# A two-layer hybrid decoder trunk: the second layer's weights loaded straight from f32, in pieces

## What was changed

The bf16 copies in DRAM and their 24 casts are gone. Layer 1's weights are loaded from the f32 inputs, cast on the way, in pieces of 256 columns, each group still as soon as its last use in layer 0 is over; Wout goes in four pieces too, for layer 0 right behind Win's groups at the start. In the first tile the attention scores of the current block come ahead of the v and zh projections, and ScalarE does its logs, decays and exponentials ahead of copying V and gh out of PSUM. For later tiles qk_cur(m, 1) stays where it was and qk_prev(g, 0) comes after the last zh projection.

```diff
--- before.py
+++ after.py
@@ -40,8 +40,6 @@
     c_cs = dt_in("c_cs", [n_tiles * 128, 64])
     out = nc.dram_tensor("out", [ROWS, D], F32, kind="ExternalOutput").ap()
     x1 = nc.dram_tensor("x1", [ROWS, D], F32, kind="Internal").ap()
-    w2 = nc.dram_tensor("w2", [D, IN_W], BF16, kind="Internal").ap()
-    wo2 = nc.dram_tensor("wo2", [2 * D, D], BF16, kind="Internal").ap()
     with ExitStack() as es:
         sb = lambda name, shape, dt: es.enter_context(nc.sbuf_tensor(name, shape, dt))
@@ -113,9 +111,11 @@
         d_const, d_lb, d_x, d_cs, d_xT, d_qaT, d_kT, d_knat = (sem("d_" + n) for n in ("const", "lb", "x", "cs", "xT", "qaT", "kT", "knat"))
-        d_OhT, d_OaT, d_xr, d_st, d_gp, d_gpre, d_cast = (sem("d_" + n) for n in ("OhT", "OaT", "xr", "st", "gp", "gpre", "cast"))
+        d_OhT, d_OaT, d_xr, d_st, d_gp, d_gpre = (sem("d_" + n) for n in ("OhT", "OaT", "xr", "st", "gp", "gpre"))
         GROUPS = {"qa": (CQA, 1024), "kv": (CKV, 256), "f": (CF, 1024), "q": (CQ, 1024), "za": (CZA, 1024), "v": (CV, 1024), "zh": (CZH, 1024)}
         d_w = [{n: sem("d_w%d%s" % (i, n)) for n in list(GROUPS) + ["o"]} for i in range(2)]
+
+        PIECES = [dict({n: 1 for n in GROUPS}, o=4), dict({n: GROUPS[n][1] // 256 for n in GROUPS}, o=4)]
         w_out_ok = sem("w_out_ok")
@@ -353,14 +353,14 @@
                 if g < N:
                     e.wait_ge(d_xT, 16 * (g + 1))
                     if new:
-                        e.wait_ge(d_w[l]["f"], 16)
+                        e.wait_ge(d_w[l]["f"], 16 * PIECES[l]["f"])
                     channels_out(g, 0, CF, p_f)
-                if m >= 0:
+                if m >= 1:
                     qk_cur(m, 1)
                 if g < N:
                     channels_out(g, 1, CF + 512, p_f)
                     if new:
...
                     channels_out(g, 2, CQ, p_q)
                 if m >= 0:
                     pv(m, 1)
@@ -371,34 +371,37 @@
                     scores(m, 1)
                 if g < N:
                     if new:
...
                     tokens_out(g, 4, CQA, 512, p_qa)
                     tokens_out(g, 5, CQA + 512, 512, p_qa)
                     if new:
...
                     tokens_out(g, 6, CKV, 256, p_kv)
                 if m >= 0:
                     hgrn_out(m, 0)
                     hgrn_kv(m, 0)
                 if g < N:
                     if new:
...
                     tokens_out(g, 7, CZA, 512, p_za)
                 if m >= 0:
                     hgrn_out(m, 1)
                     hgrn_kv(m, 1)
                 if g < N:
                     tokens_out(g, 8, CZA + 512, 512, p_za)
+                    if g == 0:
+                        qk_cur(g, 0)
+                        qk_cur(g, 1)
                     if new:
...
                     tokens_out(g, 9, CV, 512, p_v)
                     tokens_out(g, 10, CV + 512, 512, p_v)
                     if new:
...
                     tokens_out(g, 11, CZH, 512, p_zh)
+                    tokens_out(g, 12, CZH + 512, 512, p_zh)
                     if later(g):
                         qk_prev(g, 0)
-                    tokens_out(g, 12, CZH + 512, 512, p_zh)
                 if m >= 0:
                     if m % NT == 0:
                         e.wait_ge(w_out_ok, m // NT + 1)
@@ -420,11 +423,7 @@
                     if later(g):
                         qk_prev(g, 1)
                     y_part(Y1, 1, 12, 16)
-                elif g < N:
-                    qk_cur(g, 0)
-                    if later(g):
-                        qk_prev(g, 1)
-                else:
+                elif m >= 0:
                     Y1 = R[(15 * g + 14) % 4]
                     y_part(Y1, 1, 0, 8)
                     e.wait_ge(d_OhT, 16 * (m + 1))
@@ -475,7 +474,7 @@
                         e.wait_ge(p_za, 2 * g + h + 1)
                         e.wait_ge(e_O, 2 * m + h + 1) if m >= 0 else None
                         e.activation(out=ga[:, hs(h)], in_=R[(15 * g + 7 + h) % 4][:], func=AF.Silu).then_inc(c_ga, 1)
-                if g < N:
+                def values_and_output_gates():
                     for h in range(2):
                         e.wait_ge(p_v, 2 * g + h + 1)
                         e.wait_ge(e_kv, 2 * m + h + 1) if m >= 0 else None
@@ -522,6 +521,8 @@
                     e.wait_ge(e_z, m + 1)
                     e.wait_ge(e_Q, min(2 * g + 1 + h, 2 * N))
                     e.activation(out=yt[:, hs(h)], in_=R[(15 * g + 13 + h) % 4][:], func=AF.Square, accum_out=ssy[:, h:h + 1]).then_inc(e_ysq, 1)
+                if 0 < g < N:
+                    values_and_output_gates()
                 if g < N:
                     if later(g):
                         weights_prev(0)
@@ -543,7 +547,7 @@
         def dve(e):
             def fold_out(l):
-                e.wait_ge(d_w[l]["o"], 16)
+                e.wait_ge(d_w[l]["o"], 16 * PIECES[l]["o"])
                 for c in range(8):
                     ts = e.tensor_scalar_mul(out=Wout[:, c, :], in0=Wout[:, c, :], scalar1=ghead[:, l:l + 1])
                 ts.then_inc(w_out_ok, 1)
@@ -750,11 +754,17 @@
                 c0, n = GROUPS[name]
                 e.dma_start(out=dst, in_=w_in[0, :, c0:c0 + n].rearrange("(c p) n -> p c n", p=128)).then_inc(sem_, 16)
+            def out_weights(l, src):
+
+                for c0 in range(0, D, 256):
+                    e.dma_start(out=Wout[:, :, c0:c0 + 256], in_=src[:, c0:c0 + 256].rearrange("(c p) n -> p c n", p=128)).then_inc(d_w[l]["o"], 16)
+
             def weights(name, done, n):
                 c0, w = GROUPS[name]
                 e.wait_ge(done, n * NT)
-                e.dma_start(out=Win[:, :, c0:c0 + w], in_=w2[:, c0:c0 + w].rearrange("(c p) n -> p c n", p=128)).then_inc(d_w[1][name], 16)
+                for c in range(c0, c0 + w, 256):
+                    e.dma_start(out=Win[:, :, c:c + 256], in_=w_in[1, :, c:c + 256].rearrange("(c p) n -> p c n", p=128)).then_inc(d_w[1][name], 16)
             def queries(g, h):
                 e.wait_ge(e_Q, 2 * g + h + 1)
@@ -794,6 +804,7 @@
             for name in ("f", "q", "qa", "kv", "za", "v", "zh"):
                 c0, n = GROUPS[name]
                 cast_in(name, Win[:, :, c0:c0 + n], d_w[0][name])
+            out_weights(0, w_out[0])
             Tv = Tst[:].rearrange("p (a v) -> p a v", a=8)
             e.wait_ge(i_nh, 1)
             x_root(0)
@@ -801,17 +812,12 @@
                 m = g - 1
                 last = g == NT - 1 and NL > 1
                 if last:
-                    e.wait_ge(d_cast, 16 * 24)
                     weights("f", p_f, 2)
                     weights("q", p_q, 2)
                 if g + 1 < N:
                     x_root(g + 1)
                 if m >= 1:
                     y_root(m - 1)
-                if g == 1:
-
-                    e.wait_ge(d_xT, 16 * 2)
-                    e.dma_start(out=Wout[:], in_=w_out[0].rearrange("(c p) n -> p c n", p=128)).then_inc(d_w[0]["o"], 16)
                 qav = qa[:].rearrange("p (a t c) -> p a t c", a=16, t=2)
                 kk = [tk[:, i, :].rearrange("p (a c) -> p a c", a=2) for i in range(4)]
                 kdv = kdup[:].rearrange("p g u (t c) -> p g u t c", t=2)
@@ -839,15 +845,6 @@
                 if last:
                     weights("qa", p_qa, 2)
                     weights("kv", p_kv, 1)
-                if g < NT - 1 and NL > 1:
-
-                    per = -(-24 // (NT - 2))
-                    for k in range(max(0, (g - 1) * per), min(24, g * per)):
-                        if k < 16:
-                            e.dma_start(out=w2[k * 64:(k + 1) * 64, :], in_=w_in[1, k * 64:(k + 1) * 64, :]).then_inc(d_cast, 16)
-                        else:
-                            r = slice((k - 16) * 256, (k - 15) * 256)
-                            e.dma_start(out=wo2[r, :], in_=w_out[1, r, :]).then_inc(d_cast, 16)
                 if last:
                     weights("za", p_za, 2)
                 if m >= 1:
@@ -862,7 +859,7 @@
                     weights("zh", p_zh, 2)
                 if m == NT - 1 and NL > 1:
                     e.wait_ge(p_y, 2 * NT)
-                    e.dma_start(out=Wout[:], in_=wo2.rearrange("(c p) n -> p c n", p=128)).then_inc(d_w[1]["o"], 16)
+                    out_weights(1, w_out[1])
                 if g < N:
                     queries(g, 0)
                     queries(g, 1)
```

More of the change, by code:

```diff
@@ L362, in pe @@
                     if new:
-                        e.wait_ge(d_w[l]["q"], 16)
+                        e.wait_ge(d_w[l]["q"], 16 * PIECES[l]["q"])
                     channels_out(g, 2, CQ, p_q)
@@ L373, in pe @@
                     if new:
-                        e.wait_ge(d_w[l]["qa"], 16)
+                        e.wait_ge(d_w[l]["qa"], 16 * PIECES[l]["qa"])
                     tokens_out(g, 4, CQA, 512, p_qa)
@@ L377, in pe @@
                     if new:
-                        e.wait_ge(d_w[l]["kv"], 16)
+                        e.wait_ge(d_w[l]["kv"], 16 * PIECES[l]["kv"])
```

(11 more changed lines are left out.)

## The program it belongs to

```python
D_MODEL, BATCH, SEQ, DEPTH = 1024, 16, 2048, 2   # all inputs float32
def hybrid_layer(x, w_in, w_out, g_pre, g_post, lb, g_head, sinks):
    h = rms_norm(x, g_pre)
    proj = jnp.einsum('bsd,de->bse', h, w_in)            # w_in: 1024 x 6400
    q_h, f_h, i_h, z_h, q_a, k_a, v_a, z_a = jnp.split(proj, SPLIT_POINTS, axis=-1)
    o_h = hgrn2(q_h, f_h, i_h, lb)                       # 8 heads, 128 x 128 state, chunks of 64
    o_h = rms_norm(o_h, g_head).reshape(B, S, HG_WIDTH) * jax.nn.silu(z_h)
    q_a = rotary(q_a.reshape(B, S, 16, 64), pos)
    k_a = rotary(k_a.reshape(B, S, 2, 64), pos)
    o_a = sliding_window_attention(q_a, k_a, v_a, sinks) * jax.nn.silu(z_a)   # window 128
    y = jnp.einsum('bse,ed->bsd', jnp.concatenate([o_h, o_a], axis=-1), w_out)  # 2048 x 1024
    return x + rms_norm(y, g_post)
```

## Where the time went without the edit

| | |
|---|---|
| time, median of 3 runs | 2458.53 us (2454.97 to 2464.14) |
| the profiled execution | 2465.3 us, span of its slowest core (3) 2463.7 us |
| spans of the other cores | 2440.6 to 2458.1 us |
| mean granted clock, core 3 | 0.955 |
| TensorE (PE) busy | 2235.9 us, 91% of the span |
| DVE, ACT, POOL busy | 65%, 55%, 40% |
| software queue (GpSimd's) | 14720 packets, 51.91 MB, 11.2% of 16 engines |
| hardware queue (SyncE's) | 394656 packets, 193.23 MB, 35.4% |
| a group of Win, 1024 columns, from w_in (start) | median 60.6 us from issue to landing |
| the same from w2 | median 15.6 us |
| Wout from w_out, from wo2 | 36.1 us, 16.3 us |
| a cast w2<-w_in, 64 rows | median 8.9 us |

### Profiler output for the unedited kernel

One profiled execution on the slowest core, in us unless ns is written; L12 is line 12 of the kernel. 1 busy time (PEld: TensorE's weight loads), 2 busy tenths in 40 slices (PEclk: granted clock), 3 DMA queues, 4 the chain that ended last, 5 costly groups with the idle time before them and its releaser, 6 DMA issues.

```text
span 2463.7 us, 66704 instructions; the slowest of 8 cores (2440.6 to 2463.7 us)
## 1 busy us (share of the span) xinstructions
PE 2235.9 (91%) x19856; PEld 1323.6 (54%) x19856; DVE 1613.7 (65%) x4488; ACT 1361.2 (55%) x2804; POOL 974.8 (40%) x1639
## 2 busy tenths in 40 slices
PE   2569999898988999999997899999999999999996
PEld 1234555455554555655564555566556665566653
DVE  0245566666766766777765776777777777677776
ACT  1234546455564565566554565566655666556663
POOL 1124343434433434434452344444444444444443
PEclk9778789999999999999998999999999999999998
DMA  9774435555454345353457544333433333434332
GB/s 163 120 121 83 99 83 110 98 95 117 83 108 95 90 107 102 85 103 90 92 144 224 144 96 93 82 80 95 90 99 74 88 94 90 98 71 89 97 82 75
DMA packets 409726, 249.40 MB, mean 101 GB/s; under 512 B 370080, under 2 KB 371232, under 8 KB 408736
## 3 DMA queue, kind: packets, MB, share of 16 engines
q1 hardware_dynamic: 394656, 193.23, 35.4%
q0 software_dynamic: 14720, 51.91, 11.2%
HBM read 158.03 MB, written 50.86 MB: 85 GB/s over the span
## 4 chain that ended last, share of the span: by engine, by line
PE 69%; DMA 13%; issue 5%; DVE 4%; POOL 4%; ACT 2%; SPq 1%; another core or an unknown queue 1%; DVEq 0%; POOLq 0%; ACTq 0%
PE R L254 26%; PE R L262 18%; PE R L344 16%; DMA OhT<-O 8%; DMA qaT<-xn 2%; PE M L286 2%; DMA Wout<-w_out 1%; PE M L301 1%; PE M L273 1%; PE M L303 1%; DMA xT<-xn 1%; PE M L314 1%; SPq L199 1%; POOL rsh L831 1%
## 5 line engine op out<-in xcount | busy, mean ns | idle before, releaser
L254 PE MATMUL R<-Win,xT 128*128 128x512 bf16 (+1 forms) x4608 | 1010.1, 375 | 28.1 <-DMA Win<-w_in 28.1
L254 PEld LDWEIGHTS R<-Win,xT 128*128 128x128 bf16 x4608 | 441.5, 99 | 511.6 <-issue 97.4
L262 PE MATMUL R<-xT,Win 128*128 128x128 bf16 x8192 | 497.4, 221 | 45.8 <-DMA xT<-xn 42.8
L262 PEld LDWEIGHTS R<-xT,Win 128*128 128x128 bf16 x8192 | 467.9, 99 | 64.7 <-issue 63.2
L763 POOL TENSOR_TENSOR qt<-qs,Qb 128x256 bf16<-128x256 f32 x128 | 87.8, 686 | 716.8 <-ACT Qb L518 716.7
L344 PE MATMUL R<-Wout,OhT 128*128 128x512 bf16 x1024 | 274.8, 406 | 79.3 <-DMA OhT<-O 79.3
L344 PE MATMUL R<-Wout,OaT 128*128 128x512 bf16 x1024 | 253.4, 392 | 11.7 <-DVE Wout L548 11.7
L648 DVE TENSOR_TENSOR_SCAN Gb<-scm,Gb 128x520 f32<-128x520 bf16 x128 | 159.0, 1242 | 150.3 <-ACT Gb L507 150.3
L606 DVE TENSOR_TENSOR PTr<-PTr,prv 128x512 bf16<-128x512 bf16 x240 | 96.0, 421 | 226.3 <-ACT PTr L493 222.5
L473 ACT ACTIVATE Qb<-M 128x512 f32<-128x512 f32 x128 | 76.4, 597 | 257.1 <-PE M L329 242.2
L344 PEld LDWEIGHTS R<-Wout,OhT 128*128 128x128 bf16 x1024 | 98.1, 102 | 219.1 <-issue 131.1
(11 more groups left out here) (93 smaller groups left out, 3432.8 us busy)
## 6 DMA issues: line engine op xcount, KB each, us to landing
xt<-x SPq DMA_DIRECT2D x64, 512.0 KB, 4.3
xr<-x SPq DMA_DIRECT2D x64, 512.0 KB, 3.7
x<-xr SPq DMA_DIRECT2D x32, 512.0 KB, 3.2
out<-xr SPq DMA_DIRECT2D x32, 512.0 KB, 3.1
w<-w_in POOLq DMA_DIRECT2D x16, 800.0 KB, 8.9
Win<-w_in POOLq DMA_DIRECT2D x6, 2048.0 KB, 60.6
Win<-w POOLq DMA_DIRECT2D x6, 2048.0 KB, 15.6
Wout<-w_out POOLq DMA_DIRECT2D x1, 4096.0 KB, 36.1
```

What stands on the lines that cost most here:

```text
L254: mm = e.matmul(P_[:, 0:n], lhsT=xT[:, c, :], rhs=Win[:, c, c0:c0 + n], start=(c == 0), stop=(c == 7))
L262: mm = e.matmul(P_[:, a * 128:(a + 1) * 128], lhsT=Win[:, c, c0 + a * 128:c0 + (a + 1) * 128], rhs=xT[:, c, :], start=(c == 0), stop=(c == 7))
```

## A guess before measuring

The prediction took TensorE to bound a steady tile and summed 2458.5 - 85 (casts) - 15 (start) + 60 (change of layer) = 2418 us, with 8 in 10 between 2382 and 2450 us.

## Timing with the edit

Change in run time: -3.7%.

| | before | after |
|---|---|---|
| time, median | 2461.34 us (2454.97 to 2474.03, 4 runs) | 2372.08 us (2370.85 to 2407.62, 4 runs) |
| ratio | | 0.963, 95% interval 0.958 to 0.968 |
| profiled execution, span of its slowest core | 2463.7 us (core 3) | 2369.3 us (core 6) |

The change makes the kernel 89 us faster.

What follows compares the result with a forecast made beforehand.

Steps and rivals of the forecast that it cites:

- the casts in DRAM: First layer, iterations 1 to 28: casts beside the transposes cost most of 105 us lost against steady tiles; gain 85 us.
- The step that failed: Steady tiles: TensorE is the bound, with 34.18 us from one y part to the next; no gain counted there.
- The change of layer: Between the layers: loading weights from f32 costs 60 us: 40 stall, 15 output weights, 5 GpSimd issues.
- The length of the load: Change of layer: f32 groups, 98 us at the start, end near 1375 us, later with tile traffic; zh needed near 1346.
- 40 us of stall: Change of layer: estimated stall because the f32 weights land after zh needs them, near 1346 us.
- GpSimd's issues: Change of layer: some 20 more load issues of 0.9 us on GpSimd cost 5 us.
- The output weights: Change of layer: their load now needs some 36 us instead of 16.3, costing another 15 us.
- The start: First tiles: output weights queued behind Win land near 136 us, sharing queues with xT and qaT; gain 15 us.
- The low clock: First layer: some of the 105 us lost is low granted clock after the start, which may stay.
- The strongest way to be slower: Change of layer: short rows take twice as long per byte, delay O's transposes 25 us; cost 140, time 2498 us; slower 0.06.

## Afterwards

### Why the prediction came out too high

**The main cause of the gain** is that the casts in DRAM no longer stand beside the transposes of kT and OhT. Put back into the changed kernel they cost 89 us (iterations 2 to 25: 898.1 us against 808.8). The forecast had 85 us for them. The reason behind it also held: with the same casts issued where nothing waits for a transpose, the old kernel took 2367.6 us instead of 2445.4 on the slowest of cores 0 to 3, 78 us less on one chip. In the kernel before TensorE waited 46.5 us for OhT between 420 and 1040 us, in the one after not at all. So it is the place of the casts that cost, and not that they were there: moving them was worth as much as the whole change (2357.8 against 2363.5 us, median of cores 0 to 3, on two chips).

With the casts put back OhT landed after 6.8 us instead of 3.1, while a cast of 64 rows of w_in was 7.0 us in flight (medians of core 1, 600 to 1000 us). On the arbitration of the DMA engines, the Trainium skill, page "DMA: Bandwidth & Descriptors", section "Queues, rings and completion order", says that an engine goes round its queues and changes from one to the next only between packets. By that rule a transpose beside a cast is slowed and not shut out, and these times agree.

**The step that failed** is the first one: that a steady tile is bound by TensorE alone and so is left as it is. The forecast took 34.18 us for every steady tile on both sides, and did not price the one line of the diff that acts in every tile, the score matmuls qk_prev(g, 0) moved from between the two zh projections to behind them. In the kernel before TensorE had been waiting about 0.3 us in each tile for VectorE's mask ahead of the second attention group (core 3, 1420 to 2040 us: total us, times, longest):

```profile
PE M L301 <- DVE PTr L600: 4.9, 17, 0.6
```

That mask ends a chain of 14.15 us over ScalarE and VectorE that starts when ScalarE may copy out the second zh half. The two score matmuls held this up by some 0.4 us; ScalarE reads their result only after it has copied that half, so behind zh they cost nothing. The steady tile fell from 34.2 to 33.75 us. With that one line moved back the kernel took 29.5 us more (2393.0 against 2363.5 us, median of cores 0 to 3), and iterations 35 to 62 took 958.6 us where two other runs on the same chip, with the line as changed, took 944.6 and 944.2. By stretches this term is 31 of the 46 us that the sum missed by. Without it the time would have been about 2403 us, well inside the range; the 12 us of the next term would have brought it only to 2384, just inside. So this is the larger miss, and both together put the time clearly outside.

**The change of layer was over-sized**: 60 us forecast, 48 measured (iterations 31 to 34: 214.1 us against 166.6). Its parts, each by itself:

- The length of the load was foreseen well. From the first issue at 1145.9 us to the landing of the last piece at 1256.1 it is 110 us on core 6, where 98 us and some traffic were forecast. Iteration 32 took 80 us instead of 33, 47 us more, where 40 us of stall were forecast.
- The iteration in which the loads are issued got shorter, 47.8 us instead of 56.3, where the forecast counted 5 us more for GpSimd's issues. It did not count that the bf16 loads had themselves held up OaT and OhT there. In the chain of waits of the kernel before, core 3, they took 17 us each, where 3 us is usual:

```profile
1277.15 17.01 DMA OaT<-O
...
1296.49 17.50 DMA OhT<-O
```

- The output weights cost 9 us in iteration 33 (44 to 53 us), not 15.

A cost was there that the forecast had not named: GpSimd was held at its 20th and 24th issue. In the kernel after, core 1, GpSimd's line of the timeline:

```profile
1178.56 1.82 POOL L767 DMA_DIRECT2D Win<-w_in  x2
1186.57 3.50 POOL L767 DMA_DIRECT2D Win<-w_in  x4 [6.19 <-issue]
1208.71 1.76 POOL L767 DMA_DIRECT2D Win<-w_in  x2 [18.64 <-issue]
1210.46 0.71 POOL L773 TENSOR_TENSOR qt<-qs,Qb 128x256 bf16<-128x256 f32 x1
```

The queries stand behind these issues in GpSimd's program, and TensorE waited 17.3 us for them. With one load per group GpSimd had no such gap and the kernel was 18 us faster still (2345.5 against 2363.5 us, median of cores 0 to 3), 13 of them in iterations 31 to 34; 2 of the other 5 are at the start, which the pieces do not touch. So of the 48 us about 13 are the price of the pieces of 256 columns, and about 34 that of loading from f32 at all (201.0 against 166.6 us). How the 13 us divide between the short rows and the held GpSimd was not separated. That it is the queue's room that runs out is the reading at hand: 19 pieces had gone out without such a gap, the last six came in bursts, and both gaps lie inside a column group, where the program waits for nothing. No run tested it by itself.

**The start** was near: 15 us forecast, 17 measured. The output weights no longer wait for tile 1, but they push back what shares the queues with them, as forecast: xT of tile 1 took 11.2 us. Iteration 0 grew from 69.5 to 77.5 us while iteration 1 fell from 63.0 to 38.3. Not all of it is the output weights: the old kernel with nothing but its casts moved took 126.7 us for these two iterations instead of 132.5, so up to 6 of the 17 us may be the cast of iteration 1 (on two chips). What the new order of the first tile is worth no run shows. That the number is so near is in part luck.

**The low clock** was given 20 of the 105 us that the first layer lost, as something that might stay. It did not stay. With the casts moved and nothing else changed, the granted clock was 1.00 from 200 to 300 us, where the kernel before had 0.93 (core 1 of each). It was a cost of the casts themselves: with them put back TensorE's waits for OhT came to 71 us, and the other 18 of the 89 us came with a granted clock of 0.94 to 0.98.

The strongest way to be slower that the forecast named was short rows at twice the time per byte, which hold up both transposes of O, and 140 us for the change of layer. Short rows did cost more, but a third more per byte and not twice as much. They held up the transposes of O less than long rows did: TensorE waited 1.5 us for OhT with them and 10.3 us with whole groups (core 1, 1120 to 1330 us). The change of layer cost 48 us.

Together: -89 for the casts, -31 for the order of the scores (by stretches from iteration 2 on: 11.5, 3.2, 0.6, 14.0 and 1.6 us), -17 at the start, +48 at the change of layer give -89 us; measured were -89 us in the time and -87 us in the median span of cores 0 to 3.

### What to carry to other kernels

Read in every steady iteration the small wait that ends last, even where TensorE is 98% busy: here 0.3 us of idle time in each tile showed a cost of 0.5 us a tile and 31 us in all, as much as a large stall. A short instruction that stands ahead of the start of another engine's chain can be paid for in full, while one behind it may be free. Background traffic was priced here by what it met and not by its bytes: look for the stretch of the iteration in which no transfer is waited for and issue it there before giving it up. And do not cut loads finer than their consumer needs: here the pieces took a third more DMA time, and the engine that issued them was held.

### What the runs showed of the hardware

- A DMA from DRAM to DRAM with a cast, in flight together with two transposes issued one behind the other, more than doubled the time to the second one's landing (3.1 to 6.8 us); the same cast issued 13 us after that transpose cost nothing measurable (819.3 against 820.3 us over 24 iterations).
- Weight loads with a cast took a third more DMA time with f32 rows of 256 columns than with rows of 1024: 107 against 80 us of all 16 engines for 13.11 MB written.
- GpSimd's DMA issues, 0.9 us each, were not held for the first 19 loads at the change of layer; the 20th and the 24th waited 6.2 and 18.6 us on core 1, and 2.9 to 10.0 and 15.7 to 19.5 us over the eight cores. All work behind them in GpSimd's program waited too.
- Where the casts met the transposes, TensorE's granted clock was 0.94 to 0.98 over stretches of 100 to 440 us; with the same casts issued elsewhere it was 1.00.
